# A streaming encoder step on eight cores: moved loads, half-tile copies, transposes and weight copies in the projection phase

**Profile.** One profiled execution on the slowest core, in us unless ns is written; L12 is line 12 of the kernel. 1 busy time (PEld: TensorE's weight loads), 2 busy tenths in 40 slices (PEclk: granted clock), 3 DMA queues, 4 the chain that ended last, 5 costly groups with the idle time before them and its releaser, 6 DMA issues.

```text
span 652.5 us, 11030 instructions; the slowest of 8 cores (650.5 to 652.5 us)
## 1 busy us (share of the span) xinstructions
PE 639.1 (98%) x4454; PEld 584.0 (90%) x4454; DVE 340.4 (52%) x671; ACT 232.4 (36%) x607; POOL 104.4 (16%) x155
## 2 busy tenths in 40 slices
PE   8999999999999999999999999999999999999997
PEld 8888887789778888997787899999999999999997
DVE  5788858975997221057887742203322465563103
ACT  2653437573765431123434535301000333231012
POOL 0584314522441000110000000000000100000000
PEclk9999999999999999999999999999999999999999
DMA  8827203330636304644544520024799999989993
GB/s 235 269 73 194 64 1 95 121 97 7 200 105 153 106 1 112 212 128 133 188 131 133 181 75 1 1 83 132 213 276 290 272 289 284 276 252 264 284 301 132
DMA packets 19442, 103.81 MB, mean 159 GB/s; under 512 B 2242, under 2 KB 2786, under 8 KB 12096
## 3 DMA queue, kind: packets, MB, share of 16 engines
q1 hardware_dynamic: 17856, 96.39, 50.0%
q0 software_dynamic: 1536, 6.73, 3.1%
HBM read 100.19 MB, written 2.92 MB: 158 GB/s over the span
## 4 chain that ended last, share of the span: by engine, by line
PE 82%; DVE 12%; ACT 3%; issue 2%; DMA 1%; ACTq 0%; DVEq 0%; POOLq 0%
PE ps L574 79%; DVE turned L1425 2%; DVE rot L1424 1%; DMA cst<-in_cst 1%; DVE z L1400 1%; ACT sq_z L1015 1%; PE ps L677 1%; ACT z L1024 1%; ACT w_hi L1084 1%; DVE dkp L1438 1%; DVE turned L1429 1%; DVE dkp L1437 1%; PE ps L813 1%; DVE dkp L1434 1%; DVE rot L1432 1%
## 5 line engine op out<-in xcount | busy, mean ns | idle before, releaser
L574 PE MATMUL ps<-ho,wbuf 128*128 128x136 f32 (+1 forms) x1024 | 131.2, 287 | 2.2 <-ACT fm L983 1.1
L574 PEld LDWEIGHTS ps<-ho,wbuf 128*128 128x128 f32 x1024 | 127.2, 189 | 2.9 <-issue 2.6
L574 PE MATMUL ps<-xn,wbuf 128*128 128x136 f32 x832 | 97.0, 279 | 0.0
L574 PEld LDWEIGHTS ps<-xn,wbuf 128*128 128x128 f32 x832 | 96.7, 190 | 0.0
L471 POOL TENSOR_TENSOR xs_lo<-xt,xs_hi 128x512 fp32r<-128x512 f32 x42 | 63.9, 1536 | 112.4 <-ACT xs_hi L1100 112.4
L574 PE MATMUL ps<-w_hi,xs_hi 128*128 128x512 f32 x168 | 68.0, 405 | 1.6 <-issue 1.6
L574 PE MATMUL ps<-w_hi,xs_lo 128*128 128x512 f32 x168 | 66.0, 393 | 0.0
L574 PE MATMUL ps<-w_lo_dk,xs_hi 128*128 128x512 f32 x112 | 44.2, 395 | 0.0
L574 PE MATMUL ps<-hid,wbuf 128*128 128x136 f32 x352 | 40.9, 279 | 0.0
L574 PEld LDWEIGHTS ps<-hid,wbuf 128*128 128x128 f32 x352 | 40.8, 190 | 0.0
L574 PEld LDWEIGHTS ps<-w_hi,xs_hi 128*128 128x128 f32 x168 | 31.5, 188 | 8.7 <-issue 1.8
(11 more groups left out here) (254 smaller groups left out, 1088.8 us busy)
## 6 DMA issues: line engine op xcount, KB each, us to landing
wbuf<-in_w SPq DMA_DIRECT2D x55, 1024.0 KB, 7.0
wbuf<-in_w SPq DMA_DIRECT2D x32, 512.0 KB, 5.9
wbuf<-in_w SPq DMA_DIRECT2D x16, 704.0 KB, 6.4
xt<-in_x_past SPq DMA_DIRECT2D x7, 512.0 KB, 5.5
x_rows<-in_x_rows SPq DMA_DIRECT2D x7, 512.0 KB, 4.6
cst<-in_cst POOLq DMA_DIRECT2D x1, 2023.5 KB, 10.6
x_rows<-in_x_rows SPq DMA_DIRECT2D x1, 1024.0 KB, 9.1
cst<-in_cst SPq DMA_DIRECT2D x1, 768.0 KB, 4.1
```

The source lines that it names most:

```text
L574: return pe.matmul(out, lhs, rhs, start=start, stop=stop)
```

**Old kernel.**

| what | us |
|---|---|
| time before, median of 2 runs | 666.14 (655.33 and 676.95) |
| the profiled execution's own time | 654.28 |
| its span, slowest core (4) | 652.5 |
| spans of the other cores | 650.5 to 652.0 |

**Task.**

```python
rq, rk, rv, rg, dq, dk, dv, ga, gb = jnp.split(h @ w_in, SPLIT_IDX, axis=-1)
rk = rope(rk, pos) * RET_DK**-0.5           # rq the same, without the factor
dk = rope(rms_norm(dk, g_kn), pos)          # dq the same, with g_qn
o_r, S_new = retention(rq, rk, rv, past_state)
o_d = diff_attention(dq, [cache_k, dk], [cache_v, dv])
m = sigmoid(ga) * (norm(o_r) * silu(rg)) @ w_ret_br + sigmoid(gb) * norm(o_d) @ w_da_br
x = x + m @ w_out;  x = x + conv_ffn(x);  x = x + sigmoid(norm(x) @ w_ple_gate) * (ple @ w_ple)
```

**Modification.**

1. **Cached keys.** The load of `k_t` leaves its place in GpSimd's program at item 21 and goes behind the load of `s_run`, ahead of `cache_v`.
2. **Second query weights (dq1).** Their four quarters were issued after items 16, 17, 18, 19. Now each is issued in the middle of the past item after items 14, 16, 17, 18, in one loop with dk1's quarters.
3. **First value weights (rv0).** Each quarter, which followed a load of token rows at once, now waits for the middle of the next past item.
4. **Half tiles.** In the rk group ScalarE and GpSimd make the halves one further ahead of the item: at item 5 halves 11 and 12 instead of 10 and 11, at item 7 halves 13 and 14 instead of 12 and 13. At item 11 it is one half (17) instead of two; from item 13 on it is as before.
5. **Turns.** The transposes of an item's rotated rows stand behind the products of the third item after it, not the second. The last item carries two of them.
6. **Feature copies.** For dk0 and dk1 ScalarE makes four of the eight high weights, then the two feature copies, then the other four.

```diff
-TURNS = [[n - 3] * (n - 3 in ITEMS_OF[0]) + [n - 2] * (n >= 2 and n - 2 not in ITEMS_OF[0]) for n in range(len(ITEMS))]
+TURNS = [[n - 3] * (n >= 3) + [n - 2] * (n == len(ITEMS) - 1) for n in range(len(ITEMS))]
+def halves_until(n):
+    i = PAST_ITEMS.index(n)
+    return 2 * i + (5 if n in ITEMS_OF[0] else 4)
...
-            for name, items in (("dk1", PAST_OF[2][0:4]), ("dq1", PAST_OF[2][3:])):
-                for used in used_up(3 if name == "dk1" else 4):
+            for before in (3, 4):
+                for used in used_up(before):
                     sp.wait_ge(*used)
-                for j, n in enumerate(items):
-                    sp.wait_ge(S["proj"], n + 1)
-                    quarter(name, j)
+            for j, n in enumerate(PAST_OF[2][0:6]):
+                sp.wait_ge(S["proj"], n + 1)
+                if j < 4:
+                    quarter("dk1", j)
+                if j >= 2:
+                    sp.wait_ge(S["half_done"], PAST_ITEMS.index(n) + 2)
+                    quarter("dq1", j - 2)
...
                 if j < 4:
+                    sp.wait_ge(S["half_done"], PAST_ITEMS.index(n) + 2)
                     quarter("rv0", j)
...
-            tables = list(rope)
+            tables, lows = list(rope), 2 * EARLY
...
                     if n in PAST_ITEMS[EARLY - 1:]:
-                        tile_low(2 * PAST_ITEMS.index(n) + 2)
-                        tile_low(2 * PAST_ITEMS.index(n) + 3)
-                    if n == PAST_OF[2][-1] + 2:
-                        pool.wait_ge(S["proj"], PAST_OF[2][-1] + 1)
-                        pool.dma_start(k_t[:, :, TOK:KEYS], t["cache_k"]).then_inc(S["kc_in"], 16)
+                        until = halves_until(n)
+                        for j in range(lows, until):
+                            tile_low(j)
+                        lows = until
...
             pool.dma_start(s_run[:, :, :], t["state"]).then_inc(S["s_run_in"], 16)
+            pool.dma_start(k_t[:, :, TOK:KEYS], t["cache_k"]).then_inc(S["kc_in"], 16)
             pool.dma_start(cache_v[:, :], t["cache_v"]).then_inc(S["vc_in"], 16)
...
+            highs = 2 * EARLY + 2
             for kind, n in STEPS[1:]:
                 if kind == "blocks":
                     if n in (2, 4):
-                        key_high(n, range(KT))
+                        key_high(n, range(HALF))
                     if n == len(GROUPS):
                         past_high(0, 0)
                     features_out(n)
+                    if n in (2, 4):
+                        key_high(n, range(HALF, KT))
                 else:
                     if n in PAST_ITEMS[EARLY:]:
-                        tile_high(2 * PAST_ITEMS.index(n) + 2)
-                        tile_high(2 * PAST_ITEMS.index(n) + 3)
+                        until = halves_until(n)
+                        for j in range(highs, until):
+                            tile_high(j)
+                        highs = until
```

**Estimate beforehand.** TensorE, busy 98% of the span, was taken as the bound. Feature copies with half tiles 2.39, plus turns 2.6, less 0.2 at dk1, gave 4.8 us off the profiled 654.28: 649.5, range 646.9 to 654.3.

**Effect.** New time over old: 0.9908, so faster.

The changed kernel took 649.92 us in the median of 11 runs (lowest 647.68), the kernel before 656.01 in the median of 10 runs of the same series. The ratio is 0.9908, 95% interval 0.9894 to 0.9921: 6.0 us faster of 655.6, clear of noise, and within 2%. The profiled execution took 649.21, its span is 647.4 on core 3. In many executions a die, or both, showed a lower granted clock, so the ratio and the 6.0 go by the executions without that, and what follows by undisturbed cores (granted clock 0.998 or above).

A forecast was written before the change was run, and what follows sets the result against it.

The forecast's parts named there:

- The bound and where the time lies: TensorE bounds the kernel; three kinds of wait ahead of 204 us, 5.33 us in total, are the most to gain.
- Half tiles, 1.61: TensorE's wait of 1.61 us before item 8 goes, with half 12 copied ahead of ScalarE's long wait.
- Feature copies, 2.39 with the half tiles: At dq0's features TensorE starts 2.39 us earlier, counting the waits of 1.61 and 1.12 together.
- that rival: VectorE's chain before dk0's high weights slips by 0.94 us from the extra half; gain 3.9, 650.4 us; chance 0.13.
- cover of 1.7 at dk0: dk0's first low weight, delayed by four later high weights, is still ready 1.7 us before TensorE needs it.
- Split at dk1, 0.2: Splitting dk1's high weights buys nothing and leaves 0.05 us of low-weight cover; 0.2 us charged for a semaphore's delay.
- Collision (first rival, 0.20): At dk1 VectorE's low weights lose 1.9 us to GpSimd's halves; gain 2.9, 651.4 us; chance 0.20.
- Turns, 2.6: Five TensorE waits for rotated rows, 2.6 us in total, all go as turns use rows one item older.
- third rival: From 156 us VectorE is the true limit; turn waits become bank waits, 2.6 us stays, 652.1 us; chance 0.10.
- Loads, 0: Moving the loads of dq1, rv0 and the cached keys costs nothing.
- slower rival: Retention state lands late beside two other loads; slower beyond 20.4 us after issue, 655.4 us at 21.5; chance 0.04.
- The sum: Whole kernel: 2.39 + 2.6 - 0.2 = 4.8 us gained, 654.28 to 649.5 us; chance 0.50.

The follow-up runs named there:

- e2: Kernel before with only the halves made one further ahead; first item to attention values 352.06 to 352.08 us, against 352.49 to 352.67 before.
- e9: Changed kernel with dk0's feature copies ahead of all eight high weights; first item to attention values 346.98 to 347.07 us.
- e6: Changed kernel with dk1's eight high weights together again ahead of the feature copies; first item to attention values 346.00 to 346.07 us.
- e7: Changed kernel with dk1's feature copies ahead of all eight high weights; first item to attention values 348.44 to 348.47 us.
- e5: Changed kernel with cached keys, dq1 and rv0 loaded at their old places; first item to attention values 346.04 to 346.61 us.
- e8: Changed kernel with two of dk0's high weights ahead of the feature copies and dk1's eight together; ratio to the kernel before 0.9888.
- e4: Changed kernel with the old list of turns; first item to attention values 349.65 to 350.16 us.
- e0: Changed kernel run again with no further change, for comparison; first item to attention values 346.05 to 346.59 us.
- e10: Changed kernel with the retention state issued behind cached keys and cached values; first item to attention values 346.03 to 346.69 us.

**Why the prediction was right, point by point.**

- **The bound and where the time lies.** Right in place: what was gained lay in TensorE's three kinds of wait ahead of 204 us, and it arrived behind them unchanged. Wrong in size: the text called the printed 5.33 the most that the edits could take away, and they took 6.6 on core 4. From start to start the same waits are 3.4 + 0.2 for the turns, 1.9 ahead of item 8 and 1.3 ahead of dq0's features, 6.8 in all, of which 0.2 was left. (Two more, 0.3 and 0.7 in retention and softmax, lie behind 204 us, against the text's "all ahead"; no edit touched them.) On core 4 the way from item 0 to the past values is 6.6 shorter (212.17 - 21.36 = 190.81 to 184.20), that to the attention values also 6.6.
- **Half tiles, 1.61.** Right in mechanism, and its size was off: 1.9 from start to start (67.08 - 64.83 before, 65.40 - 65.01 after). That so little of it is kept alone (0.5 in e2) follows from the same rows, since the feature copies' time was said not to follow TensorE.
- **Feature copies, 2.39 with the half tiles.** Measured 2.4 on three cores, where ScalarE's first high weight stayed at its old place, as the sum had taken it, and 3.0 on the others, where it came 0.5 earlier. The text allowed for a start up to 0.94 later and had no way for an earlier one; no core was later than before, so that rival is out. Its cover of 1.7 at dk0 measured 1.3 (e9): the need was counted from the printed end of the feature products, 84.39 + 7.65 = 92.04, but item 11 started earlier, and where TensorE waits for the low weights it starts 0.88 after their beginning, not 0.67.

```profile
91.79 0.48 PE L574 MATMUL ps<-w_hi,xs_hi 128*128 128x512 f32 x1
```

- **Split at dk1, 0.2.** Right that it buys nothing (e6) and stands on almost no cover (e7). Nothing was lost, where 0.2 was charged.
- **Collision (first rival, 0.20).** Out: GpSimd lost the one meeting that there was, and the low weights kept 5.38.
- **Turns, 2.6.** The mis-sized term. The waits did go, and no bank wait followed (third rival out), but the price was taken from the column of idle time. Shown: 3.5 to 3.6.
- **Loads, 0.** Right, by e5. The slower rival needed the state to land more than 20.4 us after its issue; it landed within 10.7, and within 12.0 when it was issued last.
- **The sum.** 4.8 forecast, 6.0 measured by ratio. That the time of 649.5 lies so near to 649.92 is luck: the profiled execution, 654.28, from which the sum started, lies about 1.3 below the undisturbed runs of before (655.1 to 656.1), and that made up for the 1.2 by which the terms were short.

**What to carry to other kernels.**

On an engine that executes in program order, price a wait from the start of the instruction before to the start of the waiting one, less the same distance at a place without a wait; the printed idle time leaves the lost overlap out. Where two waits follow each other on the bounding engine and the second one's releaser doesn't move with it, price the edits together: alone the one on the first wait may look worthless, as the half tiles did with 0.5 of the 3.0 that the pair brought. And before work is put ahead of a producer, count the consumer's cover: dk0 had 1.3 us for it, dk1 next to none, from the same code.

**What the runs showed of the hardware.**

- A low half on GpSimd that began inside a back-to-back row of eight two-input VectorE instructions took 4.35 us instead of 1.27 to 1.49 and ended 1.15 after the row, and VectorE's eight took 5.38 with and without it. Ahead of dk0 a low half had stretched a VectorE instruction, in a row with no idle time printed, from 0.43 to 1.37. Why VectorE lost there and not at the low weights stays open.
- One program, one chip, one execution: on some cores the chain to dk0's weights takes 57.0 us from item 0, on others some 57.55 (57.2 and 57.3 on one core each of e8 and e4), and which cores changes from run to run. The rows show where they part. About 21.55 us from item 0 a sum of squares on VectorE (L1371) and a low half on GpSimd start within 0.2 of each other, mostly within 0.05. Core 4 and core 2 of the changed kernel:

```profile
43.08 1.87 POOL L481 TENSOR_TENSOR xs_lo<-xt,xs_hi 128x512 fp32r<-128x512 f32 x1 [3.98 <-ACT xs_hi L1109]
43.10 0.69 DVE L1371 TENSOR_TENSOR sq_ring<-sq_ring 128x512 f32<-128x512 f32 x1
...
41.09 1.32 POOL L481 TENSOR_TENSOR xs_lo<-xt,xs_hi 128x512 fp32r<-128x512 f32 x1 [3.93 <-ACT xs_hi L1109]
41.16 1.81 DVE L1371 TENSOR_TENSOR sq_ring<-sq_ring 128x512 f32<-128x512 f32 x1
```

  On every undisturbed core of the changed kernel, e0, e2, e4 to e8 and e10 the longer chain goes with VectorE losing this meeting (1.80 to 1.84 for the sum), the shorter one with GpSimd losing it (1.85 to 1.87 for the half). No run moved the meeting, so that it tips the chain is read from these rows, not shown by an experiment.
